# Reordering weight splits, evictions and combinations on ScalarE and VectorE in a two-layer hybrid decoder trunk

**Trace summary.** One profiled execution on the slowest core, in us unless ns is written; L12 is line 12 of the kernel. 1 busy time (PEld: TensorE's weight loads), 2 busy tenths in 40 slices (PEclk: granted clock), 3 DMA queues, 4 the chain that ended last, 5 costly groups with the idle time before them and its releaser, 6 DMA issues.

```text
span 1514.1 us, 27697 instructions
## 1 busy us (share of the span) xinstructions
PE 1495.0 (99%) x10898; PEld 1477.5 (98%) x10898; DVE 965.5 (64%) x1346; ACT 689.8 (46%) x1129; POOL 211.8 (14%) x175
## 2 busy tenths in 40 slices
PE   7999999999999999999999999999999999999998
PEld 7999999999999999999999999999999999999997
DVE  6454577667344588777663438788588877755443
ACT  5344332214343444555553435295563555554433
POOL 0100022333000002121210000503001111210002
PEclk9999999999999999999999999999999999999999
DMA  7312232322222212323232322212222333233211
GB/s 237 111 63 78 75 110 83 95 86 87 84 84 84 83 44 71 112 84 110 83 115 81 98 74 81 84 57 85 80 59 84 84 103 91 84 97 99 88 52 67
DMA packets 170512, 133.55 MB, mean 88 GB/s; under 512 B 4888, under 2 KB 147504, under 8 KB 170292
## 3 DMA queue, kind: packets, MB, share of 16 engines
q1 hardware_dynamic: 168756, 128.30, 28.4%
q0 software_dynamic: 1664, 3.95, 0.9%
HBM read 128.92 MB, written 3.29 MB: 87 GB/s over the span
## 4 chain that ended last, share of the span: by engine, by line
PE 95%; DVE 2%; ACT 1%; issue 1%; DMA 0%; POOL 0%; SPq 0%; POOLq 0%; ACTq 0%; DVEq 0%
PE ps L567 95%; DVE hl L1815 0%; DMA wide<-in_x_prompt_dram 0%; PE ps L632 0%; POOL xT L2229 0%; DVE wlo L1485 0%; DVE wide L2007 0%; ACT yb L1436 0%; ACT wide L1435 0%; DVE tmp L1676 0%; ACT hh L1262 0%; DVE wlo L1827 0%; ACT whi L1014 0%; DVE wide L1994 0%; ACT wide L1441 0%
## 5 line engine op out<-in xcount | busy, mean ns | idle before, releaser
L567 PE MATMUL ps<-hh,whi 128*128 128x288 f32 x2624 | 642.6, 297 | 2.2 <-DVE tmp L1676 2.0
L567 PE MATMUL ps<-hh,wlo 128*128 128x288 f32 x2624 | 637.5, 295 | 0.0
L567 PE MATMUL ps<-hl,whi 128*128 128x288 f32 x2624 | 637.4, 295 | 0.0
L567 PEld LDWEIGHTS ps<-hh,whi 128*128 128x128 f32 x2624 | 446.6, 188 | 5.0 <-DVE tmp L1676 2.5
L567 PEld LDWEIGHTS ps<-hh,wlo 128*128 128x128 f32 x2624 | 447.4, 188 | 0.0
L567 PEld LDWEIGHTS ps<-hl,whi 128*128 128x128 f32 x2624 | 447.3, 188 | 0.0
L1014 ACT ACTIVATE whi<-stage 128x1024 fp32r<-128x1024 f32 (+2 forms) x176 | 174.4, 999 | 383.7 <-PE ps L567 377.7
L1485 DVE TENSOR_TENSOR wlo<-stage,whi 128x1024 fp32r<-128x1024 f32 (+2 forms) x176 | 206.6, 1179 | 209.3 <-ACT whi L1014 209.0
L567 PE MATMUL ps<-eh,whi 128*128 128x288 f32 x512 | 151.6, 296 | 0.3 <-DVE wlo L1827 0.3
L567 PE MATMUL ps<-el,whi 128*128 128x288 f32 x512 | 151.1, 295 | 0.0
L567 PE MATMUL ps<-eh,wlo 128*128 128x288 f32 x512 | 150.5, 294 | 0.0
(11 more groups left out here) (196 smaller groups left out, 1550.1 us busy)
## 6 DMA issues: line engine op xcount, KB each, us to landing
stage<-in_ffn_w_in_dram SPq DMA_DIRECT2D x88, 512.0 KB, 4.0
stage<-in_ffn_w_out_dram SPq DMA_DIRECT2D x40, 512.0 KB, 3.8
stage<-in_gm_w_in_dram SPq DMA_DIRECT2D x32, 384.0 KB, 3.4
stage<-in_gm_w_in_dram SPq DMA_DIRECT2D x24, 512.0 KB, 3.8
stage<-in_gm_w_out_dram SPq DMA_DIRECT2D x24, 512.0 KB, 3.9
stage<-in_rg_w_in_dram SPq DMA_DIRECT2D x16, 512.0 KB, 3.8
stage<-in_rg_w_out_dram SPq DMA_DIRECT2D x8, 512.0 KB, 3.8
wide<-in_x_prompt_dram SPq DMA_DIRECT2D x2, 1024.0 KB, 7.5
```

Of the source, the lines that this page charges most:

```text
L567: return pe.matmul(out, w, x, start=start, stop=stop, skip_group_check=more)
```

**Starting point.**

- median of 3 runs: 1515.62 us (1515.58 to 1515.99)
- the profiled execution, its own time: 1515.58 us
- its span: 1514.1 us
- TensorE matmul busy: 1495.0 us (99%)
- VectorE busy: 965.5 us (64%)
- ScalarE busy: 689.8 us (46%)
- GpSimd busy: 211.8 us (14%)
- granted TensorE clock: 0.999

**Computes.**

```python
def rglru_mixer(h, conv_hist, h0, w_in, conv_w, conv_b, w_a, b_a, w_x, b_x, lam, w_out):
    y_br, x_br = jnp.split(h @ w_in, 2, axis=-1)
    gate = jax.nn.gelu(y_br)
    ...
    _, hs = lax.associative_scan(_lin_comb, (a, b), axis=1)
    out = (hs.astype(h.dtype) * gate) @ w_out
    ...

def swiglu(h, w_in, w_out):
    g, u = jnp.split(h @ w_in, 2, axis=-1)
    return (jax.nn.silu(g) * u) @ w_out
...
        x = x + rms_norm(m, g[1])
        f = swiglu(rms_norm(x, g[2]), ffn_w_in[li], ffn_w_out[li])
        x = x + rms_norm(f, g[3])
```

**Patch.** In the feed-forward input stage, VectorE makes the low part of tile n+6 after all norms, that of n+7 after the second combination and the eviction of pair 0, and the fourth combination moves ahead of the eviction of pair 1; ScalarE's two silu activations each move one split forward. In the RG-LRU block the low part of tile 15 moves behind `restart(7)`, the evictions y5 and y6 move ahead of the two `wide_lo`, and on ScalarE the split of tile 17 moves ahead of y5's gelu and the two `wide_hi` behind it. The number and the sizes of all instructions stay the same.

```diff
--- before.py
+++ after.py
@@ -1354,10 +1354,10 @@
                 silu(name, 0, 0)
                 silu(name, 0, 1)
                 split_hi(n + 6)
+                silu(name, 1, 0)
                 split_hi(n + 7)
-                silu(name, 1, 0)
+                silu(name, 1, 1)
                 split_hi(n + 8)
-                silu(name, 1, 1)
                 act.wait_ge(comb_ready, C0 + 1)
                 part_hi_of(layer, 0, quarter(hn, 0, 0))
                 part_hi_of(layer, 1, quarter(hn, 0, 1))
@@ -1453,11 +1453,10 @@
             decays(range(4, KD))
             roots(range(4, KD))
             for v in range(KD):
-                if v == 5:
-                    wide_hi("RO", 0)
-                    wide_hi("RO", 1)
-                if v in (0, 3, 4, 6):
-                    split_hi(n0 + {0: 14, 3: 15, 4: 16, 6: 17}[v])
+                if v >= 6:
+                    wide_hi("RO", v - 6)
+                if v in (0, 3, 4, 5):
+                    split_hi(n0 + (14 if v == 0 else 12 + v))
                 y_gelu(v, y_e(v))
 
             out_phase("RO")
@@ -1907,19 +1906,18 @@
                 ffn_evict(name, 0, 3, g0, first=True)
                 for k in range(2, KD):
                     last = norm(k)
-                    if k == 2:
-                        split_lo(n + 6)
                 last.then_inc(comb_ready, 1)
+                split_lo(n + 6)
                 if layer:
                     dve.wait_ge(states_saved, 1)
                 combine(0, quarter(hn, 1, 0), ALU.subtract, quarter(hn, 1, 1))
-                split_lo(n + 7)
                 combine(1, sraw_of(0), ALU.subtract, quarter(hn, 0, 0))
                 ffn_evict(name, 1, 0, g0)
                 combine(2, sraw_of(1), ALU.add, quarter(hn, 0, 1))
+                split_lo(n + 7)
+                combine(3, quarter(hn, 0, 0), ALU.subtract, quarter(hn, 1, 0))
                 ffn_evict(name, 1, 1, g0)
                 split_lo(n + 8)
-                combine(3, quarter(hn, 0, 0), ALU.subtract, quarter(hn, 1, 0))
                 part_lo_of(layer, 0, quarter(hn, 0, 0))
                 ffn_evict(name, 1, 2, g0)
                 part_lo_of(layer, 1, quarter(hn, 0, 1))
@@ -2085,20 +2083,20 @@
             scan(4)
             head(6)
             head(7)
-            split_lo(n0 + 15)
             scan(5)
             y_evict(4, y_e(4))
             restart(6)
             restart(7)
+            split_lo(n0 + 15)
             scan(6)
             scan(7)
-            wide_lo("RO", 0)
+            y_evict(5, y_e(5))
             split_lo(n0 + 16)
-            y_evict(5, y_e(5))
-            wide_lo("RO", 1)
             y_evict(6, y_e(6))
             split_lo(n0 + 17)
+            wide_lo("RO", 0)
             y_evict(7, y_e(7))
+            wide_lo("RO", 1)
 
             out_phase("RO")
             ffn_in("FI1", 1, "FO1")
```

**Forecast.** The prediction took TensorE, busy for 99% of the span, to bound the kernel. It added 3.0 us for both feed-forward stages and 1.1 for the recurrent block, 4.1 in all, giving 1519.7 us, range 1517.6 to 1521.4.

**Effect.** Slower: a run takes 0.51% more time than it did.

The changed kernel takes 1523.2 us (median of 5, 1522.82 to 1524.96), against 1515.62 us before: ratio 1.0051, 95% interval 1.0040 to 1.0063. It is slower by 7.6 us, more than the range allowed. The profiled execution took 1523.26 us, with a span of 1521.7 us.

A forecast was written before the change was run, and what follows sets the result against it.

The forecast's parts named there:

- the direction: Whole kernel: slower by over 0.2%, chance 0.76; within 0.2%, 0.20; faster by over 0.2%, 0.04.
- The late low part of tile n+6: Each feed-forward stage: low part ready behind the norms, TensorE stalls about 1.4 us, 1.5 with restart; both stages +3.0.
- Tile n+7 just in time: Feed-forward stages: tile n+7 stays just in time by 0.2 us, though its high part now waits for a silu.
- The second stage: Second feed-forward stage: same pattern as the first, a stall of about 1.4 us, 1.5 with restart.
- the step that failed: RG-LRU block: late first wide_lo, at about 1047.4, delays the output projection; earlier evictions give some back; net +1.1 us.
- the waits for evictions: RG-LRU block, output projection: evictions of y6 and y7 come sooner; the fourth tile starts at 1049.9, before at 1048.81.
- the clock term: RG-LRU block: the prediction names no fall of TensorE's clock and counts nothing for it.
- the start: Output projection, RG-LRU block: first wide_lo behind three more pieces, done at about 1047.4 instead of 1042.67; first tile needs it.
- The stall of 0.6 us for tile 15: End of the recurrent block: low part at about 1037.7, unit due at 1037.1; 0.6 us stall, hidden in the +1.1.
- The strongest case for the other side: Norms stretched less, wide_lo early enough: FFN stalls cost 2.0, block returns 2.0 or a little more; 1515.4 us.

**Why the direction was right and the size too small.**

**The main cause.** TensorE was 99% busy, and almost every wait of it lengthens the kernel. The change puts work ahead of pieces of VectorE and ScalarE that TensorE waits for, in three places: 1.5 us are lost in the first feed-forward stage, 2.6 in the second and 3.6 in the RG-LRU block, together 7.7 us, where the spans differ by 7.6. The largest is the late first `wide_lo` of the RG-LRU block: TensorE is idle for 3.8 us before it and runs at about half its clock for 3.7 us behind it. The prediction expected a loss of 4.1 us and a time of 1519.7 us; the kernel took 1523.2 us.

**The late low part of tile n+6: right.** The prediction said that moving this split behind five norms doesn't shorten VectorE's work and makes TensorE wait for 1.4 us, 1.5 with the restart, in each of the two feed-forward stages. TensorE waited 1.2 us and each stage lost 1.5 by it; with this single split moved and all else as before, the stages lost 1.47 and 1.49 us and the kernel took 1519.94 against 1516.04 us. The norm that took the split's place was stretched while GpSimd multiplied, as expected: six norms took 6.50 us, where five took 3.72 without GpSimd beside them. Six norms and the split took 7.70 us before and 7.62 after. The Trainium skill, "SBUF — State Buffer", section "Who interferes with whom", says that a VectorE instruction with two inputs in SBUF contends with a GpSimd instruction that reads SBUF, as both use a shared read interface; the trace agrees, with splits of 2.45 us beside GpSimd and 1.21 us elsewhere.

**Tile n+7 just in time: right, but it hid something.** The prediction gave this tile a margin of 0.2 us, as its high part now waits for a silu on ScalarE. In the first stage its low part was ready 18.0 us after the first scaling, where before the change it was ready after 14.3, and its unit, itself put off by the stall of n+6, followed without a wait. With the feed-forward edits alone but the split of n+6 in its old place, that delay of the unit was gone, the low part of n+7 was ready after 18.2 us, and it held TensorE for 1.25 us; the kernel took 1521.38 us, against 1521.28 with all feed-forward edits. So the moves around n+7 are a second cause as large as the first, in the same place, and each covers the other: in the first stage the late n+6 alone costs 1.47 us, the moves around n+7 without it 1.71, and both 1.53. Most of this second delay is the new place on VectorE, behind three combinations and an eviction; the wait for ScalarE, whose split stands behind the silu, adds 0.44 us. No run moved the silu alone.

**The second stage: 1.0 too small.** The prediction took it for a copy of the first and expected no later stall. It had one of 1.2 us, at the product scheme's start. A weight transfer landed after 5.5 us where 3.9 is the median of its kind, VectorE waited 1.27 us for it, and its list had no idle time left behind it to make that up before the last eviction (where before it waited 0.75 us for TensorE). In three kernels VectorE waited there, and the second stage lost more than the first by nearly as much: 1.27 us of wait and 1.03 more lost with the whole change, 1.39 and 1.16 with the feed-forward edits alone, 0.47 and 0.30 with those but n+6's split in its old place. With only n+6's split late there was no such wait, and the two stages lost the same (1.47 and 1.49). The slack that this transfer has, from the split that frees its slot to VectorE's read, fell from 4.8 to 4.3 us by the later moves, which alone would still have been enough for 3.9. Why the transfer is slow just there stays open. In these traces, one of each kernel, it goes with the later moves of the feed-forward part and not with those in the RG-LRU block.

**The RG-LRU block: the step that failed.** The prediction let the first `wide_lo` be ready at about 1047.4, so the output projection start 3.5 us later than before, let 2.4 of that come back as the waits for evictions shrank, and put the clock at nothing: a net loss of 1.1 us. Measured: the projection started 4.4 us later (counted from the restart in the first feed-forward stage), 2.3 came back, and 1.5 went to a fall of TensorE's clock: +3.6. The 2.3 and the 1.5 come from the time between the projection's start and the next feed-forward stage, which was 86.13 us before, 85.32 after, and 83.80 in the run with the clock kept up that is told below.

Most of the miss, 1.5 of 2.5 us, is the clock term, for which the prediction had nothing. TensorE was idle for 3.8 us, and for the next 3.7 us its granted clock was 0.54, close to the lower of its two levels, 1.2 GHz; pairs of matmuls came 0.48 us apart and not 0.26. That this is a cost of its own is shown by adding work: with the RG-LRU edits alone and six matmuls of no use to the result in the idle time, the projection started just as late, the clock stayed at 1.0, and the kernel took 1517.75 us, where without them it took 1520.02; 1.0 us of that shows in the two traces behind the projection's start, where they differ in nothing but the clock. The Trainium skill, "TensorE: Matmul & The Clock Gate", Part 1 ("The HAM clock gate"), says that a gate lets the array's clock run at half or full rate by how busy TensorE has been; these two runs agree.

The other 0.9 us is the start, mis-sized. The prediction counted three pieces ahead of `wide_lo` and had it ready 4.7 us later than before; there are four, two evictions and two splits (4.2 us in the trace), and `wide_lo` itself ran beside GpSimd's multiplications and took 2.55 us, where it took 1.33 before. Counted from the last scans on VectorE it was ready 5.4 us later. The stall of 0.6 us for tile 15 that the prediction named ahead of all this came, at 0.59.

**What would have avoided it.** With the RG-LRU edits and the first `wide_lo` moved one place up, ahead of a split that is needed a unit later, the idle time was 1.45 us, the clock stayed at 1.0, and the kernel took 1516.25 us, 1.0001 of before. So it isn't that early evictions are bad; they gave back about as much as expected (2.3 us for 2.4). It is that the piece on which the next phase starts was put behind one that is needed later.

**The strongest case for the other side** was that the norms are stretched less than the split, that `wide_lo` is early enough, and that the evictions' waits come back, at 1515.4 us. The waits did come back; the norms were stretched as much, and `wide_lo` was late.

**What to carry to other kernels.**

Where one engine is 99% busy, rank the pieces of the feeding engines by when that engine needs them, and keep the one that opens the next phase ahead of those that serve its middle; with the RG-LRU edits, a single place in a list was worth 3.8 us here (1520.02 to 1516.25). Price a wait of TensorE of some microseconds above its length, as its clock can fall behind it, and look at the granted clock right behind every new idle stretch. When one suspected cause is undone and nothing is won, look for a second that stands at the same place before the first is acquitted: move the one suspect alone, too.

**What the runs showed that was not expected.**

The clock fell behind short waits too. In the RG-LRU block as it was before, TensorE waits 0.2, 0.75 and 1.3 us within 5 us. The kernel before and the one with only n+6's split late ran on at 1.0. The kernel with the feed-forward edits alone, and that with the same edits but n+6's split in its old place, had the same waits and then 3.6 us at 0.53 and 3.7 us at 0.54, for 1.7 and 1.8 us each. It isn't a chance of one trace: over whole executions the mean granted clock was 0.998 in all six with the feed-forward edits alone, and 0.999 or 1.000 in all 26 of the kernel before beside them. What tells these kernels apart at that place isn't in the code of the block. One busy pattern can thus lie on either side, and a change elsewhere can move it.

The size of the loss varies as well. Of twelve executions of the changed kernel, three had a mean clock of 0.999, the profiled one among them, and took 1522.0 to 1523.5 us; five had 0.998 and took 1521.9 to 1524.5; four had 0.997 and took 1524.2 to 1525.5. So the 1.5 us that the trace shows for the clock is likely one of the smaller cases.
